# Attention scores on two row tiles of TensorE, in a hybrid decoder trunk with a fixed timetable

### What does this kernel compute?

```python
D_MODEL = 1024; BATCH = 8; SEQ = 4096; D_FF = 2816
HEAD_DIM = 64; N_Q_HEADS = 16; N_KV_HEADS = 2; WINDOW = 128
...
    qkv = x @ w_qkv + b_qkv
    ...
    k_prev = jnp.concatenate([jnp.zeros_like(k[:, :1]), k[:, :-1]], axis=1)
    v_prev = jnp.concatenate([jnp.zeros_like(v[:, :1]), v[:, :-1]], axis=1)
    kk = jnp.concatenate([k_prev, k], axis=2)
    vv = jnp.concatenate([v_prev, v], axis=2)
    scale = 1.0 / math.sqrt(HEAD_DIM)
    scores = jnp.einsum('bnqkgd,bnskd->bnkgqs', q, kk).astype(jnp.float32) * scale
    ...
    scores = jnp.where(valid[None, :, None, None], scores, NEG_INF)
    ...
    probs = jax.nn.softmax(jnp.concatenate([scores, sink], axis=-1), axis=-1)[..., :-1]
    out = jnp.einsum('bnkgqs,bnskd->bnqkgd', probs.astype(x.dtype), vv)
    return out.reshape(bsz, s, qd) @ w_o + b_o
```

### What does the change do?

- The key tile is kept once (`AK`), with both heads in its 128 rows. The two memsets and one of the two copies per tile fall away.
- The unit `asc` is one for each step and takes two banks at once. It issues four matmuls of 64 rows and 256 columns, alternating between the upper and the lower row tile; each key head has a bank of its own, with two query chunks in it. The sink's columns and the order of the probabilities follow; the moving operand of `apv` is now contiguous.
- On SyncE the input of the second stream is asked for when the second half of the first stream's input has landed, not when the first stream's first normalised chunk is ready.
- All the lists of the timetable are new; PERIOD goes from 11286 to 11366. The list of TensorE for the odd stream begins at 1031 instead of 2300 and ends at 11654 instead of 13321; that of the even stream ends at 11315 instead of 11362.

```diff
-PERIOD = 11286
+PERIOD = 11366
 FIRST_AT = (-100000, 800)
...
 def parts_of(engine, u):
+    if u[0] == "asc" and engine == "PE":
+        return 1 - u[3]
...
-        AKZ = [BIGB[s][:, 4096:4096 + 2 * (128 + T)].rearrange("p (h t) -> p h t", h=2) for s in range(2)]
+        AK = [BIGB[s][:, 4096:4096 + 128 + T] for s in range(2)]
...
             elif kind == "asc":
-                take(u, k, p["att_exp"], half * 64 + u[2] * 4 + 2 * u[3] + 2)
+                for hp in range(2):
+                    take(u[:3] + (hp,), k, p["att_exp"], half * 64 + u[2] * 4 + 2 * hp + 2)
...
                 elif kind == "asc":
-                    i, hp = u[2], u[3]
-                    blk, c = i // 4, 2 * (i % 4) + hp
-                    pe.wait_ge(p["att_q"], half * 8 + c + 1)
-                    pe.wait_ge(p["att_k"], half * 2 + 2)
-                    pe.wait_ge(p["att_kv"], half * 7 + 4)
-                    b = fill(u)
-                    pe.e.matmul(PS[b], lhsT=AQ[s][:, c, blk * 128:(blk + 1) * 128], rhs=AKZ[s][:, :, blk * 128:blk * 128 + 256],
-                                start=True, stop=True).then_inc(filled[b], 1)
+                    i = u[2]
+                    blk, c = i // 4, 2 * (i % 4)
+                    pe.wait_ge(p["att_q"], half * 8 + c + 2)
+                    pe.wait_ge(p["att_k"], half + 1)
+                    pe.wait_ge(p["att_kv"], half * 5 + 2)
+                    b = [fill(u[:3] + (hp,)) for hp in range(2)]
+
+                    for cc in range(2):
+                        for hp in range(2):
+                            rows = slice(64 * hp, 64 * hp + 64)
+                            ins = pe.e.matmul(PS[b[hp]][:, 256 * cc:256 * cc + 256],
+                                              lhsT=AQ[s][rows, c + cc, blk * 128:(blk + 1) * 128],
+                                              rhs=AK[s][rows, blk * 128:blk * 128 + 256], start=True, stop=True,
+                                              tile_position=(64 * hp, 0))
+                            if cc == 1:
+                                ins.then_inc(filled[b[hp]], 1)
...
-                    pt = APT[s][(i // 2) % 3].rearrange("p w g (c f) q -> p w (g c) f q", f=2)
+                    pt = APT[s][(i // 2) % 3].rearrange("p w g (f c) q -> p w f g (c q)", f=2)
...
-                                              rhs=pt[:, w, :, hf, :], start=(w == 0), stop=(w == 1), tile_position=(0, 64 * hf))
+                                              rhs=pt[:, w, hf], start=(w == 0), stop=(w == 1), tile_position=(0, 64 * hf))
...
-                    e.memset(AKZ[s][64:128, 0, :], 0.0).then_inc(p["att_kv"], 1)
-                    e.memset(AKZ[s][0:64, 1, :], 0.0).then_inc(p["att_kv"], 1)
-                    dve.wait_ge(p["att_kv"], base + 2)
-                    e.tensor_copy(out=AKZ[s][:, :, 0:128], in_=KC[:, :].rearrange("p (h t) -> p h t", h=2)).then_inc(p["att_kv"], 1)
+                    e.tensor_copy(out=AK[s][:, 0:128], in_=KC[:, :]).then_inc(p["att_kv"], 1)
...
             for s in range(2):
                 if s:
-                    sp.wait_ge(per[0]["xn"], 8)
+                    sp.wait_ge(xland[0][1], 16)
```

More of the change, by code:

```diff
@@ L233 @@
         (
-            9633, 9636, 9753, 9756,
+            8699, 8702, 8818, 8821,
         ),
         (
-            11318, 11321, 11438, 11441,
+            10370, 10373, 10489, 10492,
         ),
@@ L428, in build_program @@
         CARRY = sb("CARRY", [128, 8, 4], F32)
-        KC = sb("KC", [128, 256], BF16)
+        KC = sb("KC", [128, 128], BF16)
         VC = sb("VC", [128, 128], BF16)
@@ L563, in build_program @@
                 if part:
-                    take(u + (1,), k, p["att_kv"], half * 7 + 5)
+                    take(u + (1,), k, p["att_kv"], half * 5 + 3)
                 else:
-                    take(u + (0,), k, p["att_k"], half * 2 + 2)
+                    take(u + (0,), k, p["att_k"], half + 1)
             elif kind == "aq":
@@ L763, in pe_program @@
                     blk = i // 4
-                    pt = APT[s][(i // 2) % 3].rearrange("p w g (c f) q -> p w (g c) f q", f=2)
+                    pt = APT[s][(i // 2) % 3].rearrange("p w g (f c) q -> p w f g (c q)", f=2)
                     pe.wait_ge(p["att_pc"], half * 16 + i + 1)
                     pe.wait_ge(p["att_pp"], half * 16 + i + 1)
-                    pe.wait_ge(p["att_kv"], half * 7 + 5)
+                    pe.wait_ge(p["att_kv"], half * 5 + 3)
                     b = fill(u)
@@ L888, in act_program @@
                     act.wait_ge(filled[b], n)
-                    act.wait_ge(p["att_kv"], half * 7 + 3)
-                    for h in range(2):
-                        rows = slice(64 * h, 64 * h + 64)
-                        a(out=AKZ[s][rows, h, 128:128 + T], in_=PS[b][rows, :], func=AF.Identity, bias=PV[rows, BK:BK + 1],
-                          scale=1.0).then_inc(p["att_k"], 1)
+                    act.wait_ge(p["att_kv"], half * 5 + 1)
+                    a(out=AK[s][:, 128:128 + T], in_=PS[b], func=AF.Identity, bias=PV[:, BK:BK + 1],
+                      scale=1.0).then_inc(p["att_k"], 1)
                 elif kind == "aq":
@@ L1110, in dve_program @@
                 elif kind == "aset":
-                    base = half * 7
                     if k:
-                        dve.wait_ge(before["att_kv"], (k - 1) // 2 * 7 + 7)
+                        dve.wait_ge(before["att_kv"], (k - 1) // 2 * 5 + 5)
                     b, n, _ = bank[("down", k, 3, NCH - 1)]
                     dve.wait_ge(filled[b], n)
-                    e.memset(AKZ[s][64:128, 0, :], 0.0).then_inc(p["att_kv"], 1)
-                    e.memset(AKZ[s][0:64, 1, :], 0.0).then_inc(p["att_kv"], 1)
-                    dve.wait_ge(p["att_kv"], base + 2)
-                    e.tensor_copy(out=AKZ[s][:, :, 0:128], in_=KC[:, :].rearrange("p (h t) -> p h t", h=2)).then_inc(p["att_kv"], 1)
+                    e.tensor_copy(out=AK[s][:, 0:128], in_=KC[:, :]).then_inc(p["att_kv"], 1)
                     e.tensor_copy(out=AV[s][:, 0, :], in_=VC[:, :]).then_inc(p["att_kv"], 1)
                 elif kind == "akv":
-                    base = half * 7
+                    base = half * 5
                     b, n, _ = bank[u + (1,)]
@@ L1126, in dve_program @@
                                     in1=BC[:, 0:128].unsqueeze(1).broadcast_to([128, 4, 128]), op=ALU.add).then_inc(p["att_kv"], 1)
-                    dve.wait_ge(p["att_k"], half * 2 + 2)
-                    e.tensor_copy(out=KC[:, :].rearrange("p (h t) -> p h t", h=2), in_=AKZ[s][:, :, T:T + 128]).then_inc(p["att_kv"], 1)
-                    dve.wait_ge(p["att_kv"], base + 5)
+                    dve.wait_ge(p["att_k"], half + 1)
+                    e.tensor_copy(out=KC[:, :], in_=AK[s][:, T:T + 128]).then_inc(p["att_kv"], 1)
+                    dve.wait_ge(p["att_kv"], base + 3)
                     e.tensor_copy(out=VC[:, :], in_=AV[s][:, 4, :]).then_inc(p["att_kv"], 1)
@@ L1132, in dve_program @@
                     i, hp = u[2], u[3]
-                    c = 2 * (i % 4) + hp
+                    sink = 128 + 4 * (i % 4) + hp
                     b, n, _ = bank[u]
@@ L1144, in dve_program @@
                     dve.wait_ge(p["att_score"], base + 1)
-                    e.tensor_copy(out=S4[:, :, 1, 0], in_=BC[:, 128 + 2 * c:130 + 2 * c]).then_inc(p["att_score"], 1)
+                    e.tensor_copy(out=S4[:, :, 1, 0], in_=BC[:, sink:sink + 3:2]).then_inc(p["att_score"], 1)
                     dve.wait_ge(p["att_score"], base + 2)
```

### What did one profiled run look like?

How to read it: one execution, slowest core, us unless ns; L and a number is a source line. 1 busy time by engine, 2 the same in 40 slices (tenths; PEclk the granted TensorE clock), 3 DMA queues, 4 the chain that set the end, 5 groups by cost and what they waited for, 6 DMA issues and landing times.

```text
span 4679.6 us, 76114 instructions; the slowest of 8 cores (4654.1 to 4679.6 us)
## 1 busy us (share of the span) xinstructions
PE 4526.6 (97%) x24512; PEld 2066.0 (44%) x24512; DVE 2537.7 (54%) x5125; ACT 1906.7 (41%) x3773; POOL 772.9 (17%) x829
## 2 busy tenths in 40 slices
PE   6999999988999999999999999999999999999998
PEld 2444444443444444444444444444444444444443
DVE  4566526664436763557535666276653666536652
ACT  2456314543127541355314662144521546225441
POOL 1220102452010000044100000022400000004140
PEclk9999999999999999999999999999999999999999
DMA  8999988699984444444646444445375545443554
GB/s 153 167 187 231 239 216 214 152 250 225 228 202 145 149 154 142 157 128 158 197 140 175 156 139 158 136 150 176 113 208 145 171 149 155 147 153 121 165 152 122
DMA packets 256176, 786.87 MB, mean 168 GB/s; under 512 B 27056, under 2 KB 27312, under 8 KB 255792
## 3 DMA queue, kind: packets, MB, share of 16 engines
q1 hardware_dynamic: 210144, 649.34, 43.2%
q0 software_dynamic: 45648, 132.67, 18.7%
HBM read 782.94 MB, written 114.82 MB: 192 GB/s over the span
## 4 chain that ended last, share of the span: by engine, by line
PE 81%; DMA 11%; DVE 4%; issue 2%; ACT 1%; POOL 1%; SPq 0%; DVEq 0%; ACTq 0%; POOLq 0%
PE psall L655 56%; PE psall L677 21%; DMA W<-wdn 3%; DMA W<-wgu 2%; PE psall L750 1%; DMA outT<-X 1%; DMA X<-xT 1%; DMA bdn<-W 1%; DMA bgu<-W 1%; PE psall L632 1%; PE psall L712 1%; DMA W<-bgu 1%; PE psall L772 1%; DVE BIG L1067 1%; DVE HY L1067 1%
## 5 line engine op out<-in xcount | busy, mean ns | idle before, releaser
L655 PE MATMUL psall<-XN,W 128*128 128x512 bf16 x12864 | 2855.5, 380 | 37.2 <-DMA W<-bgu 14.7
L655 PEld LDWEIGHTS psall<-XN,W 128*128 128x128 bf16 x12864 | 1250.8, 98 | 1541.0 <-issue 77.3
L677 PE MATMUL psall<-BIG,W 128*128 128x512 bf16 x5632 | 1247.3, 380 | 16.3 <-DMA W<-wdn 16.3
L793 ACT ACTIVATE SG<-psall 128x512 f32<-128x512 f32 x704 | 417.8, 596 | 1402.4 <-PE psall L655 1344.9
L677 PEld LDWEIGHTS psall<-BIG,W 128*128 128x128 bf16 x5632 | 543.4, 98 | 669.5 <-issue 32.5
L1011 DVE SCALAR_TENSOR_TENSOR SG<-SG,psall 128x512 f32<-128x512 f32 x704 | 478.0, 684 | 580.8 <-ACT SG L793 579.4
L1016 DVE TENSOR_TENSOR BIG<-SG,psall 128x512 bf16<-128x512 f32 x704 | 478.8, 685 | 299.8 <-PE psall L655 296.0
L501 POOL TENSOR_TENSOR X<-FB,X 128x512 f32<-128x512 f32 x120 | 152.5, 1272 | 2053.6 <-DVE FB L1029 2052.2
L801 ACT ACTIVATE FB<-psall 128x512 f32<-128x512 f32 x256 | 152.5, 596 | 809.8 <-PE psall L677 809.8
L975 DVE TENSOR_SCALAR NR<-psall 128x128 f32<-128x128 f32 x96 | 27.7, 288 | 832.4 <-PE psall L632 832.4
L1045 DVE SCALAR_TENSOR_TENSOR XN<-X,PV,psall 128x512 bf16<-128x512 f32 x336 | 231.2, 742 | 28.0 <-PE psall L696 28.0
(11 more groups left out here) (118 smaller groups left out, 2914.9 us busy)
## 6 DMA issues: line engine op xcount, KB each, us to landing
W<-bgu SPq DMA_DIRECT2D x572, 512.0 KB, 4.3
W<-bdn SPq DMA_DIRECT2D x416, 352.0 KB, 3.2
W<-bmix SPq DMA_DIRECT2D x147, 512.0 KB, 4.0
W<-wgu POOLq DMA_DIRECT2D x132, 512.0 KB, 13.5
bgu<-W SPq DMA_DIRECT2D x88, 512.0 KB, 12.2
W<-wdn POOLq DMA_DIRECT2D x96, 352.0 KB, 10.6
bdn<-W SPq DMA_DIRECT2D x64, 352.0 KB, 9.8
X<-xT SPq DMA_DIRECT2D x16, 1024.0 KB, 17.3
```

The lines of the kernel that those rows point to most:

```text
L655: ins = pe.e.matmul(PS[b], lhsT=w[:, col + kc * 128:col + (kc + 1) * 128], rhs=src[:, kc, :], start=(kc == 0), stop=(kc == NCH - 1))
L677: ins = pe.e.matmul(PS[b], lhsT=w[:, f * 128:(f + 1) * 128], rhs=A[s][:, j, :], start=(j == 0), stop=(j == NFF - 1))
L793: a(out=SG[s][:, j % 2, :], in_=PS[b], func=AF.Tanh, scale=0.5).then_inc(p["tanh"], 1)
```

### How fast was the old version?

| | |
|---|---|
| median of three runs (lowest, highest) | 4769.26 us (4688.9, 4937.24) |
| the profiled execution | 4681.22 us |
| its span on the slowest core | 4679.6 us |
| granted clock of TensorE, mean of each core | 0.991 to 0.993 |
| TensorE busy | 4526.6 us, 97% |
| VectorE, ScalarE, GpSimd busy | 2537.7, 1906.7, 772.9 us |
| bytes moved by DMA | 786.87 MB |

### What was predicted before the run?

TensorE was taken to bound the kernel (busy 4526.6 of 4679.6 us); 20 us from row tiles, 5 from the early input request and 10 from the new order made 35 us off 4681, so about 4650 us, range 4585 to 4745.

### Did it help?

Change in run time: +1.2%.

Over six runs of each kernel the changed one had a median of 4941.66 us (4745.26 to 5342.1), the one before 4730.1 us (4688.9 to 5017.28). In several runs of both kernels one half of the chip ran at a lower granted clock (0.86 to 0.91 in the changed kernel's); those runs are left out of every comparison here, and of the changed kernel's profiled execution (5130.93 us), which was one of them, only cores of the other half are read. The others agree closely: 4745.26, 4748.84 and 4752.4 us against 4688.9, 4689.92 and 4690.94 us. The ratio is 1.0125, 95% interval 1.0107 to 1.0143: the change made the kernel about 59 us slower.

The account below looks back on a forecast made before the run.

Parts of the forecast that it names:

- The row tiles: Attention scores: if row tiles behave alike, a step goes from 0.43 to about 0.28 us; 128 steps save 20 us.
- a few more: Value product in the attention: its contiguous operand may save a few us beyond the 20 us of the score steps.
- The early request for the input: Second stream's input: an earlier request removes most of an 11.3 us wait; 5 us net after weights are pushed back.
- the payment forecast: Weight loads at the start: DMA engines are 0.83 to 0.95 busy, so the 2 MB input push pushes weights back.
- The new order: Waits for weights and 40 idle us between 480 and 1160 us: 10 us less, with little behind the estimate.
- the way to the other side: Whole kernel: streams closer while the DMA queue is full; some 60 us added waits, 4720 us; slower by over 2%: 0.07.
- the two banks of a score step: Attention scores, within the slower case: a step needs two of its stream's four banks at once, adding to the waits.

### Why was the prediction wrong?

I forecast 4650 us and a small gain. Measured were 4745.26 to 4752.4 us, 59 us slower than before. The main cause is the new timetable: put into the kernel before with the early request alone, the attention left as it was, it took 1.0105 of the time before, 49 of the 59 us. Most of that is lost where weights are read in float32 with a cast and stored back as bf16. Three terms made the sum of the forecast.

"Lost" below is the time between the starts of consecutive groups of matmuls beyond what the same group takes undisturbed, on core 3 of the kernel before and core 1 of the changed one.

**The row tiles: forecast 20 us saved, measured nothing.** The step that failed is "if row tiles behave alike, a step of scores goes from 0.43 to about 0.28 us". Inside the step the tiling works: two steps in a row start 0.229 us apart, where two old score matmuls take 0.432 us. But of 128 steps only 8 are followed by another step. Nearly all others are followed by full-array work, and there the step takes 0.325 us, and full-array work ahead of it takes 0.10 us more (1.833 instead of 1.727 us for a projection, 0.319 instead of 0.223 for four transposes). Together that is 0.43 us, the price of the old pair. In sum the steps save 13.7 us (256 times 0.216 less 128 times 0.325), and 112 entries from full-array work give back some 11 us. The runs agree: under the new timetable the kernel took 1.0105 of the time before with the old attention and 1.0125 with the new one, and the intervals overlap. I had read 0.55 us for the column-tiled value product and missed that the projection ahead of it also takes 1.82 us, which the trace of before already held. The Trainium skill states in TensorEngine Tiling (Array Packing), section Key Properties, that changing the tiling mode drains TensorE. The 0.10 us on each side agree with it, though no run shows the drain by itself. The contiguous operand of the value product, for which I allowed "a few more", gave nothing: 0.555 us before and after.

**The early request for the input: forecast 5 us net; the gain came, the net is open.** The forecast was that most of an 11.3 us wait for the second stream's input would go and that about half of it would be paid back in later weights. The last piece of that input landed at 46.5 us instead of 68.4, and the 10.5 us lost at the matmuls that sum the squares of that input fell to 0.2. In the first 480 us the waits for the float32 gate and up weights grew from 5.6 to 10.7 us, which is the payment forecast, but the first FFN of the first two tiles lost 13.6 us in all instead of 30.0. The request and the timetable were only run together, so how these 16 us divide between them is open.

**The new order: forecast 10 us less waiting, measured some 50 us more.** This step failed, carries the outcome and has the wrong sign. In the kernel before, the third tile's first FFN shared TensorE with the second tile's last one, whose weights were bf16 copies: 152 us of work lay between the first and the last of its projections (the undisturbed times of all groups there, summed). Now 95 us of work lie there for the same 22 pieces of weights, and the stretch takes 140.3 us: a piece landed every 5.4 us and feeds 3.45 us of matmuls. With these reads and the stores of their copies taken out of the changed kernel (the bf16 copies of another FFN's weights in their place) the stretch took 97.1 us and the whole 4684.88 us instead of 4745.26. The same substitution took 28 us off the kernel before (4655.39 instead of 4683.2), and the ratios leave 40 of the 59 us between the two kernels, the lowest runs 29; so 20 to 30 us of the loss lie here. The second tile's last FFN is counted in that: it loses about 9 us less in the new order. The first tile's third FFN is the second place: 30.6 us lost instead of 3.7, and with its reads and stores taken out as well the kernel took 4664.67 us (one run). That is 0.9955 of the time before, and the kernel before with the first substitution took 0.9928; so with both places out of the way some 13 of the 59 us are left between the kernels, an estimate from these two ratios. The rest of the loss, 30.9 us in the attention (11 of them the entries to the tiles, some 15 there with the timetable alone) and 12.3 us in other stages, is read from the traces only; it was not taken apart by a run.

The sum fits: 28.6 and 26.9 us more lost in the first FFN of the third tile and the third FFN of the first, 30.9 in the attention and 12.3 elsewhere, less 16.4 at the first FFN of the first two tiles and 9.5 at the second tile's last, less 12.8 of undisturbed work, is 60 us.

I had named this as the way to the other side ("the new order brings the streams closer while the DMA queue is full", some 60 us of added waits, 4720 us), with the two banks of a score step beside it. The size of the added waits was about right. The 4720 us came out 25 us too low mainly because they still took off the 20 us for the tiling. The two banks mattered only under the old timetable, where the merged step cost about 100 us at either place that was tried (at the earlier place its waits were 63.1 us for a bank and 40.8 us for a query chunk); under the new one the waits of the score step are 8.7 us. So of the orders that were run only the new one keeps the merged step's waits small, it pays for that with weights, and the new attention saves nothing that the runs can tell.

### What carries over to other kernels?

Price a tiled matmul from the start of the work ahead of it to the start of the work behind it, and count how many tiled groups stand alone; a short one between full-array work can save nothing. When a static order is redone, lay the matmul time that each piece of weights feeds (here 3.45 us) beside the time in which the next piece lands (here 5.4 us where it is cast and stored back): an order that is as good in the late stretches (TensorE busy 853.9 of 860 us against 855.5 before) can be worse at each first use. A merged unit that takes more buffers and more inputs at once can't be priced without the order around it: here it cost about 100 us in one order and little in another.

### What did the hardware show that I had not expected?

**Borders of a tiled group.** Four score matmuls on 64-row tiles cost about 0.1 us on entering (a projection ahead of them takes 1.833 us instead of 1.727), and 0.1 us on leaving (0.325 us for the four ahead of full-array work, 0.229 us ahead of four more). The column-tiled value product pays on entering too (1.820 us for the projection ahead of it); it takes 0.555 us itself, whether a projection or a row-tiled group follows.

**A wait costs more than its length.** In the third tile's first FFN of the changed kernel, where TensorE is starved of weights, the waits sum to 31.1 us, but the stretch is 43.2 us longer than with bf16 copies; in the other 12.1 us matmuls ran slower. Stretches of the changed kernel, core 1: 32 matmuls, the wait behind them, the 32 behind that wait.

```profile
1287.30:1294.40 7.10, 7.06 (x32) 3.03 (x32) 2.75 (x4) 0.89 (x2) 0.53 (x1) 1.00 1.04 190
1294.40:1300.10 5.70, 0.03 (x1) 0.06 (x2) 0.69 (x1) 0.60 (x1) 0.53 (x1) 0.85 1.03 244
1300.10:1309.70 9.60, 9.58 (x32) 3.67 (x32) 2.06 (x3) 0.60 (x1) 1.58 (x3) 0.73 1.06 214
```

The column behind the instruction counts is the granted clock: 1.00 (2.4 GHz) in the matmuls ahead of the wait, 0.85 in the 5.7 us in which TensorE stood idle, and 0.73 in the matmuls behind it; a part of each of the last two stretches was at the lower level, 1.2 GHz. The same 32 matmuls take 9.6 us instead of 7.1. So the waits of a stretch that is starved now and then say too little of what it costs.
